# The empty overflow loop moved into the middle of the experts' block, and the final norm into its end

## The chip, the cores and the metric

One core of a Trainium2 chip. The time is device microseconds of one execution, as the median of several runs. Before the change it is 1548.34 us (three runs, 1543.15 to 1550.47).

## What is computed

One inference step of a two-layer decoder on 320 token rows (256 of a prompt, 64 of eight samples), width 1024, all in float32. Layer 0 is attention beside retention, layer 1 a diagonal state-space model (S5) with a GLU. Each layer ends in a mixture of experts, and a last RMSNorm gives `y`.

```python
def _rms(x, g):
    y = x * lax.rsqrt(jnp.mean(x * x, axis=-1, keepdims=True) + EPS)
    return y * g
# in each layer, 32 experts, two per token:
hb = xf[toks] @ w13[e]
y = (silu(hb[:, :512]) * hb[:, 512:]) @ w2[e]
h = h + y_first * w_first + y_second * w_second
# at the end
y_prompt, y_sample = _rms(hp, norm_f), _rms(hs, norm_f)
```

## The kernel before

The kernel is a row of blocks. Each engine has its own instruction stream, and at a block's end all engines meet (the border, which the trace puts on the line of the `with nc.Block()`: L1750 for the experts, L2136 for S5, L2421 for GLU, L246 for a norm). h, the residual, stays on the chip as `k.h`, in three tiles of 128, 128 and 64 rows.

`experts_phase` (L1634) runs once per layer. Each expert has 32 token slots, and four experts make a quad. Its weights are three units of 2 MB (two halves of `w13`, then `w2`), and a ring of 9 slots holds three experts. SP runs far ahead: it loads unit n into the slot of unit n - 9 once that one is used. `first_used`, `gate_up` and `y_done`, counted by TensorE, free the three slots of an expert in turn (L1754 to L1761). So expert 19's units 57, 58 and 59 go into the slots of expert 16.

For expert b, which is number i of quad q, TensorE runs: the gate and up products (L1695, 64 of them); at i = 0 the combination of the quad before (L1734, L1736), whose five results VectorE adds into h (L1927 to L1930); at i = 1 the gather of the next quad's token rows (L1719, 48 products); turns of the hidden rows (L1703); the down products (L1711), whose result ScalarE and VectorE copy out. At i = 0 VectorE then makes the one-hots for the next quad (L1904 to L1914), which the gather waits for. After the last expert the last quad is combined and added.

A token beyond an expert's 32 slots belongs to an overflow lot. `list_more`, in the middle of quad 1, counts the lots (`route["total"]`) and lists their experts. Behind the last expert, TensorE, ScalarE, VectorE and SP each run `more` (L1739):

```python
eng.wait_ge(listed, 1)
total = eng.value_load(route["total"][:], min_val=0, max_val=MORE)   # L1742
with eng.If(0 < total):                                              # L1743
    with eng.Fori(0, MORE_ROUNDS) as i:
        ... four lots a round, each behind an If of its own
```

A lot of TensorE's is a small expert: 24 gather products, 3 turns, 64, 8 and 16 products, 6 of the combination; VectorE's is 46 instructions. SP's loads the lot's weights into the slots of the last expert. With no lots the engine jumps over all four bodies.

In layer 0 SP issues two large loads for the S5 block from inside the experts' block: `s5_fs` (L2561) after expert 29's down products and `s5_cs` (L2563) after expert 30's. The S5 block begins with four small loads on SP (L2139 to L2142), a copy of parts of `s5_fs` on GpSimd (L2156), turns of `s5_fs` on TensorE (L2178) and layer 1's norm on ScalarE (L2285, L2288) and VectorE.

Behind layer 1's experts comes `final_norm`, a block of its own (`norm_phase`, L221): the gain's load (L254), the square-root table (L269), the squares of three tiles (L275), inverse of all (L294, L295), root (L278), three scalings (L300), three stores (L259).

Of the kernel before, what the change touches and what calls it, by code (L numbers as in the profile page):

```python
# [19 lines left out]
P = 128  # L20
D = 1024
# [28 lines left out]
QUADS = NE // QUAD  # L50
STRIPS, WIDE = 4, D // 4
# [1582 lines left out]
def experts_phase(k, li, route, ring, place, after=None):  # L1634
# [6 lines left out]
    spare = [ring.slot(UNITS * (NE - 1) + what) for what in range(UNITS)]  # L1641
    with k.phase() as ctx:
# [28 lines left out]
        m_added, m_own, passed, listed = k.sem("m_added"), k.sem("m_own"), k.sem("m_passed"), k.sem("e_listed")  # L1671
# [7 lines left out]
        PER_MORE = 21  # L1679

# [69 lines left out]
        with nc.Block() as block:  # L1750
            @block.sync
            def _(sp):
                for unit in range(RING, UNITS * NE):
# [12 lines left out]

                def load(b):
                    sp.wait_ge(m_y, b + 1)
                    e = sp.value_load(route["experts"][0:1, bass.ds(b, 1)], min_val=0, max_val=NE - 1)
                    for what in range(UNITS):  # L1770
                        sp.dma_start(spare[what], ring.source(e, what)).then_inc(m_ready, 16)

                more(sp, load)
                sp.sem_inc(passed, 1)
# [6 lines left out]
            def _(pe):  # L1781
# [13 lines left out]
                def combine(q):  # L1795
# [3 lines left out]
                    for m in range(NO):  # L1799
                        n = NO * q + m  # L1800
                        if n >= 2:
                            pe.wait_ge(added, n - 1)
                        combine_products(m, cps[n % 2], back[q % 2], y4[q % 2], P).then_inc(combed, 1)

                gather(0)
                for b in range(NE):
# [34 lines left out]
                def extra(b):  # L1841
                    pe.wait_ge(m_picked, b + 1)
                    gathers(pick[0], SLOT).then_inc(m_gathered, 1)
                    back_turns(mixw[0], SLOT).then_inc(m_back, 1)
                    pe.wait_ge(m_xcopied, b + 1)
                    pe.wait_ge(m_ready, 16 * UNITS * (b + 1))
                    x = xgT[0][:].rearrange("p c n -> p (c n)")[:, 0:KC * SLOT].rearrange("p (c n) -> p c n", c=KC)
                    gate_up_products(pe, x, spare, gu[0], 0)
                    gate_up_products(pe, x, spare, gu[0], 1).then_inc(m_gate_up, 1)
                    pe.wait_ge(m_hidden, b + 1)  # L1850
                    pe.wait_ge(m_bcopied, b + 1)
                    hidden_turns().then_inc(m_turned, 1)
                    pe.wait_ge(m_copied, b + 1)
                    down_products(spare[2]).then_inc(m_y, 1)
                    pe.wait_ge(m_ycopied, b + 1)
                    pe.wait_ge(m_bcopied, b + 1)
                    for m in range(NO):
                        if m >= 2:
                            pe.wait_ge(m_added, NO * b + m)
                        combine_products(m, cps[m % 2], back[0], y4[0], SLOT).then_inc(m_combed, 1)  # L1860

                more(pe, extra)

            @block.scalar
            def _(act):
# [3 lines left out]

                x_copy(0)  # L1870
# [18 lines left out]

                def extra(b):  # L1890
                    act.wait_ge(m_gate_up, b + 1)
                    S.activation(act_g[HI, :], gu[0][0:64, 0:WIDE], ACT.Silu).then_inc(m_silu, 1)

                more(act, extra)

            @block.vector
            def _(dve):
# [75 lines left out]

                one_hots(route["near"], P, 0)
# [4 lines left out]
                for b in range(NE):  # L1979
# [28 lines left out]

                def step(b):
                    for t in range(TILES):  # L2010
                        for j in range(2):
                            V.tensor_scalar(one[j][:, t, 0:SLOT], route["lane"][:, 0:SLOT], dmore[:, t, j:j + 1], None, ALU.is_equal
                                            ).then_inc(m_own, 1)
                    dve.wait_ge(m_own, PER_MORE * b + 6)
                    for t in range(TILES):
                        V.tensor_tensor(pick[0][:, t, 0:SLOT], one[0][:, t, 0:SLOT], one[1][:, t, 0:SLOT], ALU.add).then_inc(m_own, 1)
                        V.tensor_scalar(part[:, t, 0:SLOT], one[0][:, t, 0:SLOT], route["weight"][:, t, 0:1], None, ALU.mult
                                        ).then_inc(m_own, 1)
                    dve.wait_ge(m_own, PER_MORE * b + 12)
                    for t in range(TILES):  # L2020
                        V.scalar_tensor_tensor(out=mixw[0][:, t, 0:SLOT], in0=one[1][:, t, 0:SLOT], scalar=route["weight"][:, t, 1:2],
                                               in1=part[:, t, 0:SLOT], op0=ALU.mult, op1=ALU.add).then_inc(m_own, 1)
                    V.tensor_scalar(dmore[:], dmore[:], -float(SLOT), None, ALU.add).then_inc(m_own, 1)
                    dve.wait_ge(m_own, PER_MORE * b + 16)
                    dve.sem_inc(m_picked, 1)
                    dve.wait_ge(m_gathered, b + 1)
                    V.tensor_copy(xgT[0][:].rearrange("p c n -> p (c n)")[:, 0:KC * SLOT], xps[:, 0, 0:KC * SLOT]).then_inc(m_xcopied, 1)
                    dve.wait_ge(m_back, b + 1)
                    V.tensor_copy(back[0][0:SLOT, :], hps[0:SLOT, P:P + NTOK]).then_inc(m_bcopied, 1)
                    dve.wait_ge(m_silu, b + 1)  # L2030
                    V.tensor_tensor(by_turn(hid[HI, :]), columns(gu[0][HI, 0:WIDE]), columns(act_g[HI, :]), ALU.mult).then_inc(m_hidden, 1)
# [604 lines left out]
```

## Time and profile before

| | |
|---|---|
| median of the runs (us) | 1548.34 |
| the profiled execution (us) | 1549.27 |
| its span in the trace (us) | 1547.4 |
| TensorE busy | 1223.8 us, 79% |
| VectorE busy | 518.2 us, 33% |
| moved by DMA | 481.55 MB, 311 GB/s on average |

The span is what the trace covers; the time of an execution is a little longer. A row of the trace has a start in microseconds from the span's start, a duration, the engine (PE is TensorE, PEld its weight loads, DVE is VectorE, ACT is ScalarE, POOL is GpSimd, SP issues DMAs; a q behind the name is the engine's sequencer), the source line and the operation. Brackets hold the idle time before it and what ended that. Layer 0's experts lie from about 378 to 830 us, layer 1's from 1081 to 1533 us.

### The profile page before, as it was taken

The page shows a single profiled execution, that of the slowest core. Times are in us where ns is not written, and L with a number is a line of the kernel's source. Part 1 is how long each engine was busy: PE and PEld are TensorE (multiplying, and loading weights), DVE is VectorE, ACT ScalarE, POOL GpSimd, SP SyncE. Part 2 cuts the span into 40 slices and gives each one's busy share as a digit, 9 for nine tenths or more (in the row PEclk, how much of TensorE's full clock was granted, in tenths as well). Part 3 has the DMA queues.
Part 4 walks back from the last instruction along what each step waited for, and adds up shares of the span by engine and source line. Part 5 has one row for each costly group of instructions (what it writes and reads, how often), then busy time and mean ns, then how long its engine had stood idle before and what let it go on. Part 6 is the DMA issues. An engine that isn't in the chain of part 4 may idle for free. (4 is left out here: it accounts for less than half of the span.)

```text
span 1547.4 us, 25964 instructions
## 1 busy us (share of the span) xinstructions
PE 1223.8 (79%) x11231; PEld 705.8 (46%) x11231; DVE 518.2 (33%) x1266; ACT 227.5 (15%) x504; POOL 168.9 (11%) x143
## 2 busy tenths in 40 slices
PE   6999787987978777688655977977897777987964
PEld 4555464435544344354323556435553343553531
DVE  6215965033343223223113391143243123133122
ACT  2011033111111000000102254021110110100101
POOL 0899811000000000000002000000000000000000
PEclk9999987896998999869986797995998998778696
DMA  6454355961999999999996025830999999999993
GB/s 225 176 191 153 121 197 179 352 285 71 427 425 425 427 425 426 427 427 425 425 426 268 2 92 179 349 143 0 389 424 425 426 425 426 426 427 426 426 426 133
DMA packets 71884, 481.55 MB, mean 311 GB/s; under 512 B 13955, under 2 KB 32131, under 8 KB 46291
## 3 DMA queue, kind: packets, MB, share of 16 engines
q1 hardware_dynamic: 66338, 466.84, 73.5%
q0 software_dynamic: 2976, 11.08, 1.9%
q10 hardware_dynamic: 2448, 1.87, 0.5%
q8 instruction: 94, 1.54, 0.4%
q14 instruction: 28, 0.22, 0.0%
HBM read 465.38 MB, written 14.39 MB: 310 GB/s over the span
## 5 line engine op out<-in xcount | busy, mean ns | idle before, releaser
L1695 PE MATMUL gu<-arena,xgT_e 128*32 128x256 f32 x4096 | 278.0, 423 | 102.6 <-DMA arena<-in_moe_w 100.9
L1695 PEld LDWEIGHTS gu<-arena,xgT_e 128*32 128x32 f32 x4096 | 141.2, 121 | 227.9 <-DMA arena<-in_moe_w 93.0
L1711 PE MATMUL yps<-arena,hidT_e 128*32 128x256 f32 x2048 | 156.4, 457 | 42.6 <-DVE hidT_e L1990 35.0
L1719 PE MATMUL xps<-pick_e,token_rows 128*128 128x128 f32 (+1 forms) x768 | 178.8, 375 | 5.3 <-DVEq L1909 5.3
L1719 PEld LDWEIGHTS xps<-pick_e,token_rows 128*128 128x128 f32 (+1 forms) x768 | 136.1, 241 | 53.6 <-issue 29.9
L1984 DVE TENSOR_TENSOR hid_e<-gu,act_g_e 64x256 f32<-64x256 f32 x64 | 38.3, 599 | 299.9 <-ACT act_g_e L1881 298.6
L668 PE MATMUL z_ps<-win_ring,xT 128*128 128x384 f32 x384 | 131.4, 500 | 0.8 <-PEq L246 0.8
L1711 PEld LDWEIGHTS yps<-arena,hidT_e 128*32 128x32 f32 x2048 | 70.9, 126 | 96.0 <-DVE hidT_e L1990 49.7
L668 PEld LDWEIGHTS z_ps<-win_ring,xT 128*128 128x128 f32 x384 | 73.5, 195 | 51.7 <-issue 6.8
L1994 DVE COPY token_rows<-yps 32x256 f32<-32x256 f32 x64 | 26.6, 415 | 169.3 <-PE yps L1711 169.3
L1703 PE MATMUL hps<-ident,hid_e 32*64 32x32 f32 x1024 | 44.3, 227 | 46.9 <-DVE hid_e L1984 46.9
L1703 PEld LDWEIGHTS hps<-ident,hid_e 32*64 32x64 f32 x1024 | 37.0, 140 | 79.3 <-DVE hid_e L1984 65.9
L1881 ACT ACTIVATE act_g_e<-gu 64x256 f32<-64x256 f32 x64 | 24.0, 375 | 325.6 <-PE gu L1695 325.6
L1887 ACT COPY token_rows<-yps 32x256 f32<-32x256 f32 x64 | 23.3, 364 | 329.3 <-PE yps L1711 329.3
L1734 PE MATMUL comb<-token_rows,back_e 128*128 128x512 f32 x128 | 66.1, 649 | 2.0 <-DVE token_rows L1995 2.0
L2446 PE MATMUL glu_ps<-arena,token_rows 128*128 128x512 f32 x128 | 58.2, 617 | 7.5 <-PEq L2136 7.5
L1922 DVE COPY xgT_e<-xps 128x512 f32<-128x512 f32 x16 | 11.1, 692 | 156.5 <-PE xps L1719 156.5
L2156 POOL COPY s_cc<-arena 128x1024 f32<-128x1024 f32 x1 | 1.0, 1036 | 566.1 <-POOLq L1750 566.1
L1277 PE MATMUL op_acc<-arena,mixT 128*128 128x512 f32 (+1 forms) x144 | 56.7, 619 | 0.5 <-ACT mixT L1310 0.5
L1927 DVE TENSOR_TENSOR h<-comb,h 128x512 f32<-128x512 f32 x64 | 44.3, 692 | 17.5 <-PE comb L1734 16.2
L2446 PEld LDWEIGHTS glu_ps<-arena,token_rows 128*128 128x128 f32 x128 | 25.2, 199 | 40.1 <-issue 40.1
L1734 PEld LDWEIGHTS comb<-token_rows,back_e 128*128 128x128 f32 x128 | 22.0, 199 | 40.3 <-DVE h L1927 21.2
(392 smaller groups left out, 1253.9 us busy)
## 6 DMA issues: line engine op xcount, KB each, us to landing
arena<-in_moe_w SPq DMA_DIRECT2D x192, 2048.0 KB, 38.2
win_ring<-in_w_in_even SPq DMA_DIRECT2D x12, 1536.0 KB, 10.8
arena<-in_s_w_glu SPq DMA_DIRECT2D x4, 2048.0 KB, 11.1
arena<-in_w_out_even SPq DMA_DIRECT2D x4, 1536.0 KB, 12.1
scratch_s_cs<-w_cs POOLq DMA_DIRECT2D x8, 576.0 KB, 4.3
arena<-scratch_s_cs SPq DMA_DIRECT2D x1, 4608.0 KB, 35.9
scratch_s_fs<-token_rows POOLq DMA_DIRECT2D x8, 512.0 KB, 3.0
arena<-scratch_s_fs SPq DMA_DIRECT2D x1, 4096.0 KB, 36.1
```

Of the source, the lines that this page charges most:

```text
L668: last = nc.tensor.matmul(zp[:, t, n % 2, 0:NB], k.xT[:, c, P * t:P * (t + 1)], wr[:, r, c, :], start=c == 0, stop=c == KC - 1)
L1277: last = nc.tensor.matmul(out, mixT[:, c, P * t:P * t + ROWS[t]], wo[:, c, half * 512:(half + 1) * 512], start=c == 0, stop=c == KM - 1)
L1695: last = nc.tensor.matmul(out[STRIP[q], 0:WIDE], x[:, c, :], units[half][:, at:at + WIDE], start=c == 0, stop=c == KC - 1)
L1703: last = nc.tensor.matmul(hps[64 * q:64 * q + 64, j * SLOT:(j + 1) * SLOT], hid[strip, 64 * j:64 * j + 64], k.ident[strip, strip], start=T ...
L1711: last = nc.tensor.matmul(yps[STRIP[q], 0:WIDE], hidT[:, j, :], w2[:, at:at + WIDE], start=j == 0, stop=j == 3)
L1719: last = nc.tensor.matmul(xps[:].rearrange("p a b -> p (a b)")[:, c * n:(c + 1) * n], xn[0:r, t, c * P:(c + 1) * P], rows_of[0:r, t, 0:n], ...
L1734: return nc.tensor.matmul(to[:], lhs, y[0:n, half * 512:(half + 1) * 512], start=True, stop=True)
L1881: S.activation(act_g[HI, :], gu[b % 2][0:64, 0:WIDE], ACT.Silu).then_inc(silu, 1)
L1927: V.tensor_tensor(h_part(t, half), to[:], h_part(t, half), ALU.add).then_inc(made, 1)
L1984: V.tensor_tensor(by_turn(hid[HI, :]), columns(gu[b % 2][HI, 0:WIDE]), columns(act_g[HI, :]), ALU.mult).then_inc(hidden, 1)
L1994: own.inc(V.tensor_copy(y4[q % 2][STRIP[i], 0:WIDE], yps[STRIP[0], 0:WIDE]))
L2446: last = nc.tensor.matmul(acc[:, m % 2, part, :], zT[:, c, P * t:P * (t + 1)], wg[2 * half + part][:, c, :], start=c == 0, stop=c == KC - 1)
```

## The change

The empty or full loop over overflow lots moves from behind the last expert to behind expert 16's down products (`MORE_AT`), in both layers and on all four engines. The lots use the slots of expert 16, so SP passes the loop before it loads unit 57, and then waits until TensorE has left the loop (`m_left`). On VectorE it stands between expert 16's copies and the one-hots for quad 5. In layer 1 the final norm's steps are put into the experts' block: a memset at its start, the gain's load behind the last weight load into work space that is no longer used, the square-root table behind ScalarE's last copy, and square, inverse, root, scaling and store tile by tile as h's tiles are complete. The block of its own is gone. The bodies of the lots keep their work, with other buffers.

```diff
+MORE_AT = 16
-    spare = [ring.slot(UNITS * (NE - 1) + what) for what in range(UNITS)]
+    spare = [ring.slot(UNITS * MORE_AT + what) for what in range(UNITS)]
+    more_q = MORE_AT // QUAD
@@ SP
                 for unit in range(RING, UNITS * NE):
                     e, what = divmod(unit - RING, UNITS)
+                    if e == MORE_AT and what == 0:
+                        more(sp, load)
+                        sp.wait_ge(m_left, 1)
...
                 if after:
                     after(sp, y_done)
-                sp.wait_ge(y_done, NE)
...
-                more(sp, load)
-                sp.sem_inc(passed, 1)
+                if final:
+                    sp.wait_ge(mixed, QUADS)
+                    sp.dma_start(f_gain, final["gain"].partition_broadcast(P)).then_inc(f_gained, 16)
+                    for t in range(TILES):
+                        sp.wait_ge(f_normed, t + 1)
+                        sp.dma_start(final["rows"][t], xn[0:ROWS[t], t, :]).then_inc(f_stored, 16)
+                    sp.wait_ge(f_stored, 16 * TILES)
@@ TensorE
                     down_products(units[2]).then_inc(y_done, 1)
+                    if b == MORE_AT:
+                        pe.sem_inc(m_y, 1)
+                        more(pe, extra)
+                        pe.sem_inc(m_left, 1)
                 combine(QUADS - 1)
-                pe.sem_inc(m_y, 1)
...
-                more(pe, extra)
@@ ScalarE
+                if final:
+                    act.wait_ge(f_blank, 1)
                 x_copy(0)
...
-                more(act, extra)
+                    if b == MORE_AT:
+                        more(act, extra)
+                if final:
+                    S.activation(f_root[:, 3:4], f_ss[:, 3:4], ACT.Sqrt)
+                    for t in range(TILES):
+                        act.wait_ge(added, NO * (QUADS - 1) + min(2 * t + 2, NO))
+                        S.activation(xn[0:ROWS[t], t, :], k.h[0:ROWS[t], t, :], ACT.Square,
+                                     accum_out=f_ss[0:ROWS[t], t:t + 1]).then_inc(f_squared, 1)
+                        act.wait_ge(f_inverted, t + 1)
+                        S.activation(f_root[:, t:t + 1], f_ms[:, t:t + 1], ACT.Sqrt).then_inc(f_rooted, 1)
@@ VectorE
-                def add_all(q):
+                def add_all(q, final=None):
...
+                        if final and m == NO - 1:
+                            f_invert(0)
                         adds(cps[n % 2], m, added)
...
+                def f_invert(t):
+                    dve.wait_ge(f_squared, t + 1)
+                    own.do(V.tensor_scalar(f_ms[:, t:t + 1], f_ss[:, t:t + 1], 1.0 / D, EPS, ALU.mult, ALU.add))
+                    V.reciprocal(f_ms[:, t:t + 1], f_ms[:, t:t + 1]).then_inc(f_inverted, 1)
+                def f_scale(t):
+                    r = ROWS[t]
+                    dve.wait_ge(f_gained, 16)
+                    dve.wait_ge(f_rooted, t + 1)
+                    V.scalar_tensor_tensor(out=xn[0:r, t, :], in0=k.h[0:r, t, :], scalar=f_root[0:r, t:t + 1],
+                                           in1=f_gain[0:r, :], op0=ALU.mult, op1=ALU.mult).then_inc(f_normed, 1)
+                if final:
+                    V.memset(f_ss[:], 1.0).then_inc(f_blank, 1)
                 one_hots(route["near"], P, 0)
...
+                        if b == MORE_AT:
+                            dve.wait_ge(added, NO * more_q)
+                            V.tensor_scalar(dmore[:], route["dest"][:], -float(SLOT * NE), None, ALU.add).then_inc(m_own, 1)
+                            dve.sem_inc(m_added, 1)
+                            more(dve, step)
                         one_hots(dsh[:, q + 1], P, (q + 1) % 2)
...
-                add_all(QUADS - 1)
-                dve.wait_ge(added, NO * QUADS)
-                own.do(V.tensor_scalar(dmore[:], route["dest"][:], -float(SLOT * NE), None, ALU.add))
-                dve.sem_inc(m_added, 1)
...
-                more(dve, step)
+                add_all(QUADS - 1, final)
+                if final:
+                    f_scale(0)
+                    f_invert(1)
+                    f_invert(2)
+                    f_scale(1)
+                    f_scale(2)
```

`program` drops `final_norm(k)` and hands `final` (the gain and the three output rows) to layer 1's `experts_phase`.

## Rows read from the trace of the kernel before

**Rows 1.** The page: span; the costliest group of instructions (busy us, mean ns, idle before, releaser)

```profile
span 1547.4 us, 25964 instructions
...
L1695 PE MATMUL gu<-arena,xgT_e 128*32 128x256 f32 x4096 | 278.0, 423 | 102.6 <-DMA arena<-in_moe_w 100.9
```

**Rows 2.** Busy time by stretch: engines' us (count), granted clock, DMA share, GB/s

```profile
1260.00:1320.00 60.00, 44.17 (x479) 23.70 (x475) 14.60 (x38) 4.97 (x14) 0.00 (x0) 0.80 1.01 426
```

**Rows 3.** Lines L1743, L1750: count, duration ns min/median/max, first and last start

```profile
L1743 PEldq COMPARE_BRANCH  x2: 3385/4888/6390, 828.2 to 1531.2; - x2
L1743 DVEq COMPARE_BRANCH  x2: 72/72/72, 831.2 to 1534.0; - x2
...
L1750 PEldq DRAIN  x2: 15/47/79, 834.7 to 1534.7; - x2
L1750 DVEq DRAIN  x2: 60/66/72, 837.8 to 1534.6; - x2
```

**Rows 4.** Timeline, end of layer 0's experts: start us, us, what, [idle before <-releaser]

```profile
829.26 0.69 DVE L1930 TENSOR_TENSOR h<-comb,h 64x512 f32<-64x512 f32 x1
...
838.10 1.28 ACT L2285 ACT_TABLE_LOAD   x1 [16.45 <-PEq L1750]
...
841.15 1.57 PEld L2178 LDWEIGHTS s_ps<-ident,arena 128*128 128x128 f32 x8 [13.53 <-issue]
```

**Rows 5.** Timeline, VectorE across the border from GLU to layer 1's experts

```profile
1063.69 1.26 DVE L1904 TENSOR_SCALAR work_e<-lane,near 128x128 f32<-128x128 f32 x6 [0.32 <-PEq L2421]
```

**Rows 6.** Timeline of SP, the two loads for the S5 phase

```profile
792.42 0.43 SPq L2561 DMA_DIRECT2D arena<-scratch_s_fs  x1
805.11 0.32 SPq L2563 DMA_DIRECT2D arena<-scratch_s_cs  x1
```

**Rows 7.** The page, DMA issues: count, KB each, median us from issue to landing

```profile
arena<-scratch_s_cs SPq DMA_DIRECT2D x1, 4608.0 KB, 35.9
...
arena<-scratch_s_fs SPq DMA_DIRECT2D x1, 4096.0 KB, 36.1
```

**Rows 8.** Timeline, behind experts 16 and 17, layer 0 then layer 1

```profile
600.06 1.25 DVE L1904 TENSOR_SCALAR work_e<-lane,dsh_e 128x128 f32<-128x128 f32 x6
...
606.77 8.52 PE L1719 MATMUL xps<-pick_e,token_rows 128*128 128x128 f32 x48
...
629.52 1.93 PE L1695 MATMUL gu<-arena,xgT_e 128*32 128x256 f32 x32 [2.97 <-DMA arena<-in_moe_w]
...
1303.11 1.24 DVE L1904 TENSOR_SCALAR work_e<-lane,dsh_e 128x128 f32<-128x128 f32 x6
...
1311.41 15.06 PE L1719 MATMUL xps<-pick_e,token_rows 128*128 128x128 f32 x48
...
1366.80 2.39 PE L1695 MATMUL gu<-arena,xgT_e 128*32 128x256 f32 x32 [2.42 <-DMA arena<-in_moe_w]
```

**Rows 9.** Weight loads of L1376 issued from 585 to 600 us

```profile
L1376 SPq DMA_DIRECT2D arena<-in_moe_w x3: 328/328/328, 587.1 to 599.3; - x3
...
DMA to landing us min/median/max: 39.9/42.3/43.6
```

**Rows 10.** Timeline, end of layer 1's experts and the final norm

```profile
1528.69 0.69 DVE L1927 TENSOR_TENSOR h<-comb,h 128x512 f32<-128x512 f32 x1 [1.01 <-PE comb L1734]
...
1532.34 0.69 DVE L1930 TENSOR_TENSOR h<-comb,h 64x512 f32<-64x512 f32 x1
...
1534.91 1.28 ACT L269 ACT_TABLE_LOAD   x1 [10.23 <-PEq L1750]
...
1536.45 1.06 ACT L275 ACTIVATE xn_nf<-h 128x1024 f32<-128x1024 f32 x1
1537.41 0.19 ACT L275 ACTIVATION_READ_ACCUMULATOR xn_nf<-h 128x1 f32 x1
...
1539.70 0.17 DVE L294 TENSOR_SCALAR ss_nf<-ss_nf 128x4 f32<-128x4 f32 x1 [4.66 <-ACT xn_nf L275]
...
1540.36 3.67 DVE L300 SCALAR_TENSOR_TENSOR xn_nf<-h,rstd_nf,gain_nf 128x1024 f32<-128x1024 f32 x3 [0.27 <-ACT rstd_nf L278]
```

More of the change, by code:

```diff
@@ L1631, in choose, with experts_phase @@
         own.inc(V.tensor_copy(route["cnt"][:], self.turn[:, 0, 0:NE]))
-def experts_phase(k, li, route, ring, place, after=None):
+def experts_phase(k, li, route, ring, place, after=None, final=None):
     nc = k.nc
@@ L1679, in experts_phase @@
         PER_MORE = 21
+        if final:
+            f_gain = work[:, 0:D]
+            f_ss, f_ms, f_root = (sb("final_" + n, [P, 4]) for n in ("ss", "ms", "root"))
+            f_blank, f_gained, f_squared, f_inverted, f_rooted, f_normed, f_stored = (k.sem("f_" + n) for n in
+                "blank gained squared inverted rooted normed stored".split())
         def h_part(t, half):
@@ L1752, in _, with load @@
             def _(sp):
+                def load(b):
+                    sp.wait_ge(m_y, b + 1)
+                    e = sp.value_load(route["experts"][0:1, bass.ds(b, 1)], min_val=0, max_val=NE - 1)
+                    for what in range(UNITS):
+                        sp.dma_start(spare[what], ring.source(e, what)).then_inc(m_ready, 16)
                 for unit in range(RING, UNITS * NE):
                     e, what = divmod(unit - RING, UNITS)
+                    if e == MORE_AT and what == 0:
+                        more(sp, load)
+                        sp.wait_ge(m_left, 1)
                     if what == 0:
@@ L1803, in combine, with extra @@
                         combine_products(m, cps[n % 2], back[q % 2], y4[q % 2], P).then_inc(combed, 1)
+                def extra(b):
+                    pe.wait_ge(ycopied_v, MORE_AT + 1)
+                    pe.wait_ge(ycopied_a, MORE_AT + 1)
+                    pe.wait_ge(added, NO * more_q)
+                    pe.wait_ge(m_picked, b + 1)
+                    gathers(pick[mb], SLOT).then_inc(m_gathered, 1)
+                    back_turns(mixw[mb], SLOT).then_inc(m_back, 1)
+                    pe.wait_ge(m_xcopied, b + 1)
+                    pe.wait_ge(m_ready, 16 * UNITS * (b + 1))
+                    x = xgT[mb][:].rearrange("p c n -> p (c n)")[:, 0:KC * SLOT].rearrange("p (c n) -> p c n", c=KC)
+                    gate_up_products(pe, x, spare, gu[0], 0)
+                    gate_up_products(pe, x, spare, gu[0], 1).then_inc(m_gate_up, 1)
+                    pe.wait_ge(m_hidden, b + 1)
+                    pe.wait_ge(m_bcopied, b + 1)
+                    hidden_turns().then_inc(m_turned, 1)
+                    pe.wait_ge(m_copied, b + 1)
+                    down_products(spare[2]).then_inc(m_y, 1)
+                    pe.wait_ge(m_ycopied, b + 1)
+                    pe.wait_ge(m_bcopied, b + 1)
+                    for m in range(NO):
+                        if m >= 2:
+                            pe.wait_ge(m_added, NO * b + m)
+                        combine_products(m, cps[m % 2], back[mb], y4[mb], SLOT).then_inc(m_combed, 1)
                 gather(0)
@@ L2002, in _ @@
                         list_more()
-                add_all(QUADS - 1)
-                dve.wait_ge(added, NO * QUADS)
-                own.do(V.tensor_scalar(dmore[:], route["dest"][:], -float(SLOT * NE), None, ALU.add))
-                dve.sem_inc(m_added, 1)
[L2009 to L2031, printed above, removed]
-                    dve.wait_ge(m_turned, b + 1)
-                    V.tensor_copy(hidT[:].rearrange("p j n -> p (j n)"), hps[:, 0:P]).then_inc(m_copied, 1)
-                    dve.wait_ge(m_y, b + 2)
-                    for s in range(STRIPS):
-                        V.tensor_copy(y4[0][0:SLOT, WIDE * s:WIDE * (s + 1)], yps[STRIP[s], 0:WIDE]).then_inc(m_own, 1)
-                    dve.wait_ge(m_own, PER_MORE * b + 20)
-                    dve.sem_inc(m_ycopied, 1)
-                    for m in range(NO):
-                        dve.wait_ge(m_combed, NO * b + m + 1)
-                        dve.wait_ge(m_added, NO * b + m + 1)
-                        t, half = OUTS[m]
-                        if t < 2:
-                            V.tensor_tensor(h_part(t, half), cps[m % 2][:], h_part(t, half), ALU.add).then_inc(m_added, 1)
-                        else:
-                            V.tensor_tensor(h_part(2, 0), cps[m % 2][0:64, :], h_part(2, 0), ALU.add).then_inc(m_own, 1)
-                            V.tensor_tensor(h_part(2, 1), cps[m % 2][64:128, :], h_part(2, 1), ALU.add).then_inc(m_added, 1)
@@ L2577, in program @@
                 glu_phase(k, zT, glu, ahead, freed, place, route)
-            experts_phase(k, 1, route, ring, place)
-        final_norm(k)
+            yp = outs["y_prompt"].rearrange("b (t p) d -> t p (b d)", p=P)
+            final = {"gain": ins["norm_f"], "rows": [yp[0], yp[1], outs["y_sample"].rearrange("n t d -> (n t) d")]}
+            experts_phase(k, 1, route, ring, place, final=final)
 INPUTS = ("x_prompt", "x_sample", "cache_v", "state_ret", "page_table",
```

79 lines of the change are left out of this document (47 added, 32 removed).

## The prediction

> **What bounds the kernel now.** I read the page first: the span is 1547.4 us, and the costliest group, the gate and up products of line 1695, has 102.6 us of idle time before it, nearly all of it ended by a weight load [rows 1]. Then the table by stretch: inside the experts' blocks the DMA share is 1.01 and 426 GB/s move, while TensorE is busy 44.17 us of 60 [rows 2]. So the 32 experts of a layer are paced by the weight stream. Work that TensorE or VectorE do late there costs nothing until the stream itself pauses, and a gain has to come from places where the stream is not the limit: the two ends of the experts' blocks.
>
> The same page shows how many overflow lots there are. Line 1695 issues 64 products per expert; 2 layers of 32 experts make 4096, and 4096 stand there [rows 1]. No lot overflows, so before and after alike the loop is only entered, found empty and jumped over. The change moves the jump, not work.
>
> **What the jump costs today.** Four engines run it at the end of each block. On TensorE the branch takes 6.39 us in layer 0 (from 828.2 until its drain at 834.7) and 3.39 us in layer 1 (1531.2 to 1534.7). VectorE's branch itself takes 0.07 us, yet in layer 0 its drain comes at 837.8, 6.5 us later, and in layer 1 after 0.5 us [rows 3]. In layer 0 the last addition into h ends at 829.26 + 0.69 = 829.95, and the next block begins at 838.10 [rows 4]. For a border without such a jump there is one row: from GLU to the experts VectorE is idle 0.32 us [rows 5]. So 8.15 - 0.32 = 7.8 us of layer 0's border belong to the jump, with the last engine, VectorE, setting the end.
>
> By the Trainium skill (Runtime: NRT & Kernel Launch, Instruction fetch mechanics) a taken branch whose target is outside the prefetched pages has to fetch the target's page by DMA before it goes on. The trace agrees as far as it goes: TensorE's branch crosses four bodies of 121 products and costs microseconds, more so with the S5 loads still moving. The rule speaks against this change, since the jump now stands where the stream is full; what it would make of the time is the third rival below.
>
> **Part 1, the border of layer 0: -7.8 us.** Nothing but the additions is left at the end, so the S5 block can begin at 829.95 + 0.32 = 830.3 instead of 838.1. Is something else late then? The S5 block's first TensorE and GpSimd work needs the 4 MB of `s5_fs`: issued at 792.42 [rows 6], landed 36.1 us later [rows 7], at 828.5. That is 1.8 us early. `s5_cs` lands at 805.11 + 35.9 = 841.0 [rows 6, 7], but only products far into the block read it. The four small loads at the block's start queue behind it on SP and land no earlier than now; their first reader, GpSimd's skip table, is needed late. From there on every load is triggered by work in the block, so the shift lasts to the end. Bounds: 7.8 at most; none if TensorE is still held until 841.15, where it starts now with no releaser shown [rows 4]. I take 7.8, because TensorE then comes from straight code and the border row of that kind is 0.32 us.
>
> **Part 2, the end of layer 1: -4.6 us.** Today: last addition ends at 1532.34 + 0.69 = 1533.03; jump and border until 1534.91, where the table load (1.28 us) starts; three squares of 1.15 us each by start (1536.45 to 1537.60); inverse and root for all tiles between 1539.70 and 1540.36 (0.66 us, about 0.4 inverse and 0.25 root); three scalings in 3.67 us, ending at 1544.03 [rows 10]. After: the table load moves behind ScalarE's last copy, beside TensorE's last combination, and is free; if ScalarE were late it would cost its 1.28. Tile 0 of h is complete at 1528.69 + 0.69 = 1529.4 [rows 10], its square at 1530.6, hidden behind the next additions. VectorE inverts tile 0 ahead of the fifth addition pair: +0.4, so the additions end at 1533.45. Root 0 and square 1 run on ScalarE beside them. Then on VectorE scaling 0 (1.2) to 1534.7, inverse 1 to 1535.1, root 1 on ScalarE to 1535.35, and only now square 2, since ScalarE stands in the wait for inverse 1: to 1536.5. Inverse 2 to 1536.9, scalings 1 and 2 (2.45) to 1539.35. Gain 1544.03 - 1539.35 = 4.7, less about 0.1 for the memset put ahead of the layer's one-hots, which ScalarE's first copy also waits for: 4.6. The stores behind it keep their length. The gain load is issued once SP has sent the last weight load; it moves from 1534.9 to some 50 us earlier, lands behind those weights, and is read only at 1533.45, so it is hidden; if it were not, it would cost a few us. Bounds: 3.1 (no overlap but the jump, the border and the table load saved) to 5.8 (square 2 hidden as well).
>
> **Part 3, the jump in mid-layer: 0, covered.** After expert 16's down products TensorE, VectorE, ScalarE and SP each pass the empty loop. No row shows that jump under a full stream. The near bound is what layer 0's border shows, 6.39 us on TensorE and 7.8 us from last work to drain on VectorE [rows 3, 4]; below, the 3.39 us of the quiet border; above, the time a queued load waits, some 40 us [rows 9]. I take 6.4 and 7.8, since loads were moving there too.
> - VectorE stands ahead of quad 5's one-hots, which begin at 600.06 and 1303.11 [rows 8]. With 7.8 us more, and 2.0 us for the first two steps, the picks are ready at 609.9 and 1312.9. TensorE's gather, which waits for them, starts now at 606.77 and 1311.41 [rows 8]: 3.1 and 1.5 us late. Its own 6.4 us lie beside this, not on top.
> - The lateness meets the next waits for the stream: 2.97 us at 629.52 and 2.42 us at 1366.80 [rows 8]. There TensorE is back in step, but for 0.1 us in layer 0.
> - SP no longer sends unit 57 (expert 19's first third) after expert 16's first use, but after TensorE's release, with 58 and 59 held behind it. In layer 0 that load now goes at 587.1 and lands 39.9 us or more later [rows 9], at 627.0 or after. One unit takes 4.9 us (2048 KB at 426 GB/s), so the stream needs it from 622.1 on. Expert 16's products are over when VectorE has copied them (600.06); with 6.4 us for the branch and 0.9 allowed for reading the count, TensorE has passed by 607.4. That leaves some 15 us; the load then waits less in the queue and lands when it did.
> - The moved `dmore` and its wait for additions that VectorE has already made are 0.2 us in the same cover. If the cover were gone, part 3 would cost up to 7.8 us a layer.
>
> **Sum.** 7.8 + 4.6 = 12.4 us off. The profiled execution took 1549.27 us, so 1536.9 for it; the median of the runs is 0.93 lower, 1548.34, which gives 1535.9: **1536 us**.
>
> **The rivals.**
> - *Layer 0's border gives little.* TensorE may be held at 841.15 by its code or by traffic that drains only at 841.0. For it: 3 us between the block's start and TensorE's, with no releaser [rows 4]. Against: `s5_fs` is there at 828.5, and ScalarE's norm, which runs first, doesn't need TensorE. Then 1 us or so is won there: 1548.3 - 4.6 - 1 = 1543.
> - *The mid-layer lateness reaches the path.* A second late code page behind the branch doubles the stall, and a slow gather (15.06 against 8.52 us for the same 48 products, [rows 8]) lengthens it. Against: the stream's queue is 40 us deep. If 3 to 6.4 us a layer stay, the total is 1542 to 1549; no change.
> - *The fetch waits like a queued load.* Then TensorE stands about 40 us at expert 16, SP with it, and the stream runs dry from 622 to 641 in layer 0, and as long in layer 1: 1536 + 38 = 1574, slower. It decides from a stall of 26 us on, where twice the excess over 20 us eats the 12.4. Against: with two large loads queued, 6.39 us was the branch's whole time [rows 3].
>
> By the Trainium skill (DMA: Bandwidth & Descriptors, Queues, rings and completion order) each DMA engine takes packets from the queues in turn, so a code page waits for packets, not for the whole queue ahead; that speaks against the last case. No run here shows it under the full weight stream; by it part 3 stays hidden and the sum is the forecast.
>
> **How the numbers follow.** Forecast 0.64, first rival 0.17, second 0.12, third 0.07. About 0.5% (7.7 us) is what a measurement of this kernel can tell from no change; that is 1540.6 and below. The forecast lies there save for a few hundredths; of the first rival a tenth, of the second a third: 0.68 faster. No change 0.24; slower 0.08. The forecast's own range is 1532 to 1540 (the bounds of part 2 and the spread of the runs, 1543.15 to 1550.47). With the first rival and most of the second, 1531 to 1545.5 holds 8 in 10; the third is left out.
>
> **What would show it.** Right: the S5 block begins about 0.4 us after layer 0's last addition; a TensorE branch of 3 to 10 us behind expert 16; the DMA share still 1.0 in the stretches around it; the square-root table loaded before the last additions; the last scaling some 6 us after the additions. Wrong: a slice behind expert 16 with the DMA share well under 1; TensorE in the S5 block idle long after the block's start; a last scaling that waits for the gain.

## The result and the profile after

The changed kernel takes 1530.6 us in the median (four runs, 1529.90 to 1533.03); the kernel before takes 1546.11 beside it (four runs, 1543.15 to 1550.47). The ratio is 0.99, 95% interval 0.9871 to 0.993. It is faster, as forecast, but by 15.5 us where 12.4 had been worked out, and it lies 0.4 us under the low end of the range, 1531.0.

The page and the table by stretch of the changed kernel (columns as in [rows 1, 2]), once around the moved jump:

```profile
span 1527.7 us, 25962 instructions
...
L1703 PE MATMUL gu<-arena,xgT_e 128*32 128x256 f32 x4096 | 284.0, 430 | 123.5 <-DMA arena<-in_moe_w 105.2
```

```profile
600.00:610.00 10.00, 3.78 (x45) 1.84 (x40) 3.08 (x14) 0.73 (x2) 0.00 (x0) 0.66 1.00 420
...
1290.00:1300.00 10.00, 1.93 (x14) 0.68 (x15) 3.52 (x15) 0.00 (x0) 0.00 (x0) 0.63 1.01 419
```

There are 4096 gate and up products as in [rows 1]: no lot ran. TensorE loses most of a slice behind expert 16, and the DMA share stays at 1.00. The branch itself (line 1751 now, the view of [rows 3]), and the chain of waits in layer 1 with start, length and what:

```profile
L1751 PEldq COMPARE_BRANCH  x2: 6302/6398/6495, 600.4 to 1287.6; - x2
L1751 DVEq COMPARE_BRANCH  x2: 72/72/72, 602.1 to 1289.2; - x2
```

```profile
1288.24 6.18 issue
1294.43 1.93 PE gu L1703 x14
1296.36 4.25 issue
1300.61 5.96 PE gu L1703 x50
```

TensorE's branch takes 6.4 us under the full stream, what the old one took at layer 0's border [rows 3]. In layer 1 a second stop of 4.25 us follows after 14 of expert 17's 64 products.

The border of layer 0, in the timeline (columns as in [rows 4]):

```profile
828.63 0.69 DVE L1956 TENSOR_TENSOR h<-comb,h 64x512 f32<-64x512 f32 x1
829.59 0.32 SPq L2188 DMA_DIRECT2D s_a<-scratch_s_a  x1
829.61 1.28 ACT L2334 ACT_TABLE_LOAD   x1 [6.83 <-PEq L1758]
...
829.64 1.04 POOL L2205 COPY s_cc<-arena 128x1024 f32<-128x1024 f32 x1 [557.22 <-DMA arena<-scratch_s_fs]
```

The block begins 0.29 us behind the last addition (8.15 before, [rows 4]). GpSimd's first copy was released by the landing of `s5_fs`, at the very moment that the block began: that load is what is late next.

The final norm, same view:

```profile
1512.08 1.28 ACT L1914 ACT_TABLE_LOAD   x1
...
1518.16 0.69 DVE L1956 TENSOR_TENSOR h<-comb,h 64x512 f32<-64x512 f32 x1
...
1518.77 1.27 DVE L2053 SCALAR_TENSOR_TENSOR token_rows<-h,final_root_e,work_e 128x1024 f32<-128x1024 f32 x1
...
1520.34 0.20 ACT L1920 ACTIVATE final_root_e<-final_ms_e 128x1 f32<-128x1 f32 x1 [1.51 <-DVE final_ms_e L2047]
1520.45 1.04 ACT L1917 ACTIVATE token_rows<-h 64x1024 f32<-64x1024 f32 x1
...
1521.61 0.15 DVE L2046 TENSOR_SCALAR final_ms_e<-final_ss_e 128x1 f32<-128x1 f32 x1 [1.31 <-ACT token_rows L1917]
...
1521.88 2.47 DVE L2053 SCALAR_TENSOR_TENSOR token_rows<-h,final_root_e,work_e 128x1024 f32<-128x1024 f32 x2
```

The table load lies beside TensorE's last combination, square 2 stands behind root 1 as foreseen, and the last scaling ends 5.50 us behind the last addition, where it was 11.00 [rows 10].

**By stage.** Lengths between landmarks of each timeline, in us: layer 0's experts (first gate product to last addition), border, S5 block, these three together, GLU block, layer 1's experts, last addition to last scaling. The kernels other than before and after are those of the experiments below. Layer 0's experts and S5 trade time (453.6 with 118.5, 450.0 with 121.7), so they are read together.

| kernel | experts 0 | border | S5 | together | GLU | experts 1 | norm |
|---|---|---|---|---|---|---|---|
| before | 451.3 | 8.15 | 121.6 | 581.1 | 104.0 | 451.4 | 11.0 |
| before_again | 451.4 | 7.62 | 122.1 | 581.1 | 104.0 | 448.0 | 11.3 |
| layer1_new | 451.6 | 7.77 | 121.8 | 581.2 | 104.1 | 451.4 | 5.5 |
| after | 450.7 | 0.29 | 118.3 | 569.3 | 101.7 | 451.3 | 5.5 |
| after_again | 453.6 | 0.29 | 118.5 | 572.4 | 101.8 | 451.3 | 5.5 |
| layer0_new | 450.0 | 0.29 | 121.7 | 571.9 | 102.1 | 448.1 | 11.2 |
| after_noloop | 450.8 | 0.28 | 121.1 | 572.2 | 102.0 | 448.3 | 5.5 |
| before_noloop | 450.7 | 0.82 | 120.6 | 572.1 | 102.0 | 448.2 | 9.9 |
| pe_jump_x5 | 463.8 | 0.29 | 119.9 | 584.0 | 103.9 | 460.7 | 5.5 |

Two things stand here that the prediction doesn't have. S5 and GLU, which the change doesn't touch, are shorter. And an experts' block has more than one length with the same code (before and before_again: 451.4 and 448.0 in layer 1).

### The profile page after: what moved, and what is told of

Its sections match the earlier page's. It is cut to its first block and busy times, and to the rows that moved or that the text cites. A ratio compares the mean times of both kernels' runs of the same rounds, so it can differ in the third digit from the quotient of the medians.

```text
span 1527.7 us, 25962 instructions
## 1 busy us (share of the span) xinstructions
PE 1196.7 (78%) x11231; PEld 687.3 (45%) x11231; DVE 517.2 (34%) x1270; ACT 228.3 (15%) x506; POOL 167.1 (11%) x143
## 5 line engine op out<-in xcount | busy, mean ns | idle before, releaser
L1703 PE MATMUL gu<-arena,xgT_e 128*32 128x256 f32 x4096 | 284.0, 430 | 123.5 <-DMA arena<-in_moe_w 105.2
L1719 PE MATMUL yps<-arena,hidT_e 128*32 128x256 f32 x2048 | 150.4, 443 | 42.6 <-DVE hidT_e L2074 34.6
L1727 PE MATMUL xps<-pick_e,token_rows 128*128 128x128 f32 (+1 forms) x768 | 158.6, 343 | 5.4 <-DVEq L1935 5.4
L2068 DVE TENSOR_TENSOR hid_e<-gu,act_g_e 64x256 f32<-64x256 f32 x64 | 38.3, 598 | 316.1 <-ACT act_g_e L1903 314.8
L1727 PEld LDWEIGHTS xps<-pick_e,token_rows 128*128 128x128 f32 (+1 forms) x768 | 121.1, 216 | 47.7 <-issue 18.4
L1948 DVE COPY xgT_e<-xps 128x512 f32<-128x512 f32 x16 | 11.1, 692 | 136.4 <-PE xps L1727 136.4
## 6 DMA issues: line engine op xcount, KB each, us to landing
arena<-in_s_w_glu SPq DMA_DIRECT2D x4, 2048.0 KB, 10.6
arena<-in_w_out_even SPq DMA_DIRECT2D x4, 1536.0 KB, 12.4
arena<-scratch_s_fs SPq DMA_DIRECT2D x1, 4096.0 KB, 37.2
```

What stands on the lines that cost most here:

```text
L1703: last = nc.tensor.matmul(out[STRIP[q], 0:WIDE], x[:, c, :], units[half][:, at:at + WIDE], start=c == 0, stop=c == KC - 1)
L1719: last = nc.tensor.matmul(yps[STRIP[q], 0:WIDE], hidT[:, j, :], w2[:, at:at + WIDE], start=j == 0, stop=j == 3)
L1727: last = nc.tensor.matmul(xps[:].rearrange("p a b -> p (a b)")[:, c * n:(c + 1) * n], xn[0:r, t, c * P:(c + 1) * P], rows_of[0:r, t, 0:n], ...
L2068: V.tensor_tensor(by_turn(hid[HI, :]), columns(gu[b % 2][HI, 0:WIDE]), columns(act_g[HI, :]), ALU.mult).then_inc(hidden, 1)
```

## The experiments

**The two layers apart.** One kernel has layer 0 as changed and layer 1 with the final norm as before (layer0_new), one the reverse (layer1_new); the kernels before and after ran once more beside them.

`experts_phase_old` is the function of the kernel before.

```diff
@@ layer1_new
-                experts_phase(k, 0, route, ring, place, load_s5)
+                experts_phase_old(k, 0, route, ring, place, load_s5)
@@ layer0_new
-            experts_phase(k, 1, route, ring, place, final=final)
+            experts_phase_old(k, 1, route, ring, place)
+        final_norm(k)
```

> The kernel before, unchanged, for a second profile and a closer time. Theory (the two borders give the gain, 7.8 and 5.5 us; what is left of the 19.7 us between the two profiles is how long the S5 and GLU blocks happen to run): the time is the one of before, 1543 to 1550, and from execution to execution the S5 block (121.6 us in the profile of before) and the GLU block (104.0) move by 1 us or more; here they come out below those lengths. Rival (the S5 block is shorter because it starts while loads still move): the S5 block again takes 121.6 within 0.3, and after_again's 118.3 within 0.3.

> The changed kernel, unchanged, for a second profile and a closer time. Theory: 12.5 to 15 us below before on the same chip (7.8 for layer 0's border, 5.5 for the end, up to 2 from the blocks behind). Rival of a lasting gain in the S5 and GLU blocks: 17 to 20 us below. Either way TensorE's branch behind expert 16 again takes 6 to 7 us in both layers and layer 0's border 0.3 us.

> Layer 0 as changed, layer 1 and the final norm as before. Theory: 7.8 us less than before, perhaps 1 to 2 more behind it. Rival (layer 0's border is given back in the S5 block): within 2 us of before. Rival (a lasting gain in the S5 block of 3 us and more): 11 us and more below before.

> Layer 0 as before, layer 1 with the loop behind expert 16 and the final norm in its block. Theory: 5.5 us less than before, all of it behind layer 1's last addition. Rival (the mid-layer jump costs the stream time): under 4 us, with layer 1's experts, from the first gate product to the last addition, over 452 us long (451.4 before).

Measured: before_again 1547.85 us (ratio 1.0007, 0.9996 to 1.0018), after_again 1531.64 (0.9908, 0.9893 to 0.9923), layer0_new 1535.03 (0.9928, 0.9914 to 0.9943), layer1_new 1542.46 (0.9974, 0.9962 to 0.9987). By the ratios, against 1546.5 for before on that chip, layer 0's part gives 11.1 us and layer 1's 4.0; their sum, 15.1, lies near the two kernels' own 14.2 and 15.5. So the surplus is layer 0's: 11.1 for the 7.8 of the sum. Layer 1 gives 0.6 less than its 4.6, although its norm is 5.6 us shorter. The expectation for before_again failed: its S5 and GLU blocks came out no shorter than in before (122.1 and 104.0), so what is won behind the border lasts, as the rival of layer0_new had it (11 us and more). layer1_new lies between theory and rival: 4.0, with the experts at 451.4 as before.

**Without the loop.** In before_noloop and after_noloop the engines wait for the list of lots and go on; the loop over overflow lots is left out (these inputs have none).

```diff
             eng.wait_ge(listed, 1)
-            total = eng.value_load(route["total"][:], min_val=0, max_val=MORE)
-            with eng.If(0 < total):
...
```

> The kernel before with the loop over overflow lots left out on all engines (its lots would not be worked off; these inputs have none), nothing else changed. Theory (layer 0's border costs 7.5 us by itself, and the stall of TensorE there makes the S5 and GLU blocks 3.3 and 2.2 us longer through a lower clock and later loads): layer 0's border 0.3 us, S5 118 to 120 us, GLU 101.7 to 102.2, the end of layer 1 9.6 to 9.9 us from last addition to last scaling (11.0 before); 11 to 14 us less than before. Rival (S5 and GLU are shorter for another reason, the code's new place): S5 121.8, GLU 104.0, 9 us less.

> The changed kernel with the loop over overflow lots left out on all engines (its lots would not be worked off; these inputs have none). Theory (the jump behind expert 16, 6.4 us on TensorE and a second stall behind it, is covered by the weight stream): same time as the changed kernel, 1530 to 1532.5. Rival (part of the jump reaches the path in each layer): 3 to 8 us less than the changed kernel, with experts' blocks of under 449 us.

Measured: 1534.77 us (0.9927, 0.9899 to 0.9955) and 1528.79 (0.9894, 0.9872 to 0.9917), with 1547.08 for before. The old place of the loop costs some 11 to 12 us: 9.0 in experts, border and S5 together, 2.0 in GLU, and 1.1 at the end of layer 1 (9.9 for 11.0). This shows that the gain of layer 0 comes from the jump's leaving the border. The new place costs about 2 us (against 1530.6 and 1531.64): layer 1's experts take 448.3 us without the loop.

**More jumps in mid-layer.** The empty loop stands three (shown) and five times on TensorE behind expert 16.

```diff
-                        more(pe, extra)
+                        for _ in range(3):
+                            more(pe, extra)
```

> The changed kernel with the empty loop three times in a row on TensorE behind expert 16, once on the other engines. TensorE stands there about 3 x 6.4 + 4 = 23 us, and SP's next load goes out some 20 us after expert 16's products. Theory (the cover ends at a stall of about 20 us, where the ring of nine slots runs dry): 0 to 5 us above the changed kernel, in all. Rival (the cover is only the waits for the stream seen in the trace, 3 to 6 us): each further jump costs its 6.4 us in both layers, 26 us above the changed kernel.

> The changed kernel with the loop five times on TensorE behind expert 16. With three, the stalls came to about 20 us and the time to 1535.8, some 4 to 5 us above one. Five are 32 to 35 us of branches a layer. Theory (cover of some 15 to 20 us, past which each microsecond is lost): 14 us more a layer than with three, so about 1536 + 28 = 1564, with a range of 1556 to 1570, and a slice behind expert 16 with the DMA share well under 1. Rival (the stream's queue of 40 us covers it, as the third case of the prediction has it from 26 us on, 2 x 7 us): about 1545 to 1550.

Measured: 1535.81 us (0.9928, 0.9901 to 0.9955) and 1554.28 (1.0064, 1.0041 to 1.0086). Two stretches of each in layer 0 by the table (pe_jump_x3 first), and TensorE's first products behind the jumps, of pe_jump_x3 in layer 0 and of pe_jump_x5 in both layers:

```profile
610.00:620.00 10.00, 0.00 (x0) 0.00 (x0) 2.33 (x10) 0.00 (x0) 0.00 (x0) 0.50 0.98 399
620.00:630.00 10.00, 7.16 (x73) 4.18 (x74) 0.60 (x1) 0.38 (x1) 0.00 (x0) 0.64 0.83 334
```

```profile
610.00:620.00 10.00, 0.00 (x0) 0.00 (x0) 0.00 (x0) 0.00 (x0) 0.00 (x0) 0.50 0.87 359
620.00:630.00 10.00, 0.00 (x0) 0.00 (x0) 0.00 (x0) 0.00 (x0) 0.00 (x0) 0.50 0.13 46
```

```profile
622.85 5.74 PE L1703 MATMUL gu<-arena,xgT_e 128*32 128x256 f32 x64 [21.19 <-issue]
```

```profile
631.09 5.58 PE L1703 MATMUL gu<-arena,xgT_e 128*32 128x256 f32 x64 [31.77 <-issue]
...
1335.69 6.55 PE L1703 MATMUL gu<-arena,xgT_e 128*32 128x256 f32 x64 [30.92 <-issue]
```

With three the share of the stream just begins to fall, and the time is 4 to 5 us above one jump, inside the expected 0 to 5; with five it is 0.13 for a whole slice, and TensorE is idle for 31.8 and 30.9 us. The excess over 20 us, 11.8 and 10.9, makes 22.7; the time rose by 22.6 to 23.7 (against 1531.64 and 1530.6; 24 to 25 by the ratios), of which GLU's 103.9 in place of 101.8 is 2. The last down products start 11.2 and 9.7 us later than in after_again, which by the idle time leaves a cover of 20.6 and 21.2. So the cover is about 20 us a layer, as the third rival took it. My figure for five jumps, 1564, took 14 us more a layer than with three; it was 10.6 (31.8 less 21.2).

**ScalarE's order in the norm.** Squares 1 and 2 stand ahead of roots 1 and 2.

```diff
                         S.activation(xn[0:ROWS[t], t, :], k.h[0:ROWS[t], t, :], ACT.Square,
                                      accum_out=f_ss[0:ROWS[t], t:t + 1]).then_inc(f_squared, 1)
-                        act.wait_ge(f_inverted, t + 1)
-                        S.activation(f_root[:, t:t + 1], f_ms[:, t:t + 1], ACT.Sqrt).then_inc(f_rooted, 1)
+                        if t == 0:
+                            f_sqrt(0)
+                    f_sqrt(1)
+                    f_sqrt(2)
```

> The changed kernel with ScalarE's last steps in another order: square 0, root 0, squares 1 and 2, then roots 1 and 2. Theory (square 2 stands behind the wait for inverse 1, so VectorE is idle 1.3 us before inverse 2): from last addition to last scaling 4.2 us in place of 5.5. Rival (VectorE's scalings alone set the end): 5.2 to 5.5 us. The time of an execution moves by 1.3 us at most, below what the runs can tell.

> The kernel of norm_order once more, the neighbour of warm_half. Theory and rival agree: 1530 to 1532; layer 1's last scaling 4.26 us behind the last addition. If the clock of the last products splits the blocks, its layer 1 block is 448.1 or 451.4, and its time goes with that.

Measured: 1530.98 us (0.9903, 0.9876 to 0.9931), again 1529.35 (0.9888, 0.9872 to 0.9905). The last scaling ends 4.26 and 4.27 us behind the last addition (5.50): the 1.24 us are shown in the stage, and are too few to be told in the medians.

**Who is late in layer 1?** In sp_free SP neither passes the loop nor waits for TensorE's release; in pe_straight TensorE has no loop. Each thus leaves out one engine's part of the work on overflow lots.

```diff
@@ sp_free
-                    if e == MORE_AT and what == 0:
-                        more(sp, load)
-                        sp.wait_ge(m_left, 1)
@@ pe_straight
-                        more(pe, extra)
+                        pe.wait_ge(listed, 1)
```

> The changed kernel, but SP neither passes the empty loop nor waits for TensorE's release, so it sends the units 57 to 59 as the slots of expert 16 come free; the other three engines keep the loop. The question is what makes layer 1's experts' block 451.3 us with the jump and 448.2 us without. Theory A (the hold on SP: three units sent late in a bunch thin the stream): the block falls to about 448.2 and the median to about 1528. Theory B (TensorE's stall behind the branch, 6 us and then 4 us more): the block stays at 451.3 and the median at 1530.5 to 1531.6. Theory C (VectorE's jump makes the gather late, and TensorE meets the stream later): also 451.3.

> The changed kernel, but TensorE goes straight on behind expert 16 (it only waits for the list of lots, which is long there) while SP, ScalarE and VectorE keep the loop and SP still waits for TensorE's release. Theory B (TensorE's own stall costs layer 1's 3 us): layer 1's experts' block falls from 451.3 to about 448.2 us and the median from about 1531 to about 1528.5. Theories A (the hold on SP) and C (VectorE's late one-hots): it stays at 451.3 and about 1531. If SP's hold costs only because TensorE's release comes late, this and the kernel in which SP isn't held both fall to 448.

Measured: 1533.52 us (0.993, 0.9904 to 0.9955) and 1530.85 (0.9908, 0.9888 to 0.9928), and layer 1's experts take 451.4 us in both. sp_free's runs (1530.37 to 1536.88) are too wide to tell its median from the changed kernel's. By the expectations theories A and B fall and C, VectorE's jump, was not tested by itself; but the rows show that the length has two causes. The last down products start, counted from the layer's first gate product, at 438.8 to 438.9 us in four kernels without a jump in layer 1, at 439.3 in the before shown and in pe_straight (there TensorE, not the stream, came last), at 440.1 to 440.4 in after, after_again, layer1_new, sp_free and both norm_order, at 441.7 in pe_jump_x3. So TensorE's stall, and not the hold on SP, makes the stream's end 1 to 1.5 us late (pe_straight keeps VectorE's jump too, and has 439.3). What follows on those products depends on the clock. First the end of pe_straight, then of after_noloop, timelines of TensorE:

```profile
1508.72 2.83 PE L1719 MATMUL yps<-arena,hidT_e 128*32 128x256 f32 x32 [0.39 <-DVE hidT_e L2074]
1512.52 5.69 PE L1742 MATMUL comb<-token_rows,back_e 128*128 128x512 f32 x8 [0.97 <-DVE token_rows L2079]
```

```profile
1508.64 1.93 PE L1719 MATMUL yps<-arena,hidT_e 128*32 128x256 f32 x32 [1.28 <-DMA arena<-in_moe_w]
1511.55 3.89 PE L1742 MATMUL comb<-token_rows,back_e 128*128 128x512 f32 x8 [0.98 <-DVE token_rows L2072]
```

The same two groups take 8.5 us in one and 5.8 in the other; the granted clock of the block's last 12 us is 0.72 and 1.00.

**Filling TensorE's gaps at the end.** Products of 128x512 into a part of PSUM that nobody reads, in the last three experts' gaps of both layers, on top of norm_order; warm_half has half of them or fewer.

```diff
+                def filler(b, n):
+                    for _ in range(n if b >= NE - 3 else 0):
+                        nc.tensor.matmul(xps[:, 0], xgT[(QUADS - 1) % 2][:, 0], xgT[(QUADS - 1) % 2][:, 0:4].rearrange("p c n -> p (c n)"),
+                                         start=True, stop=True)
...
+                    filler(b, 4)
                     ring.wait(pe, UNITS * b)
...
```

> The changed kernel with ScalarE's order as in norm_order, and with filler products in both layers: for the last three experts TensorE runs ten products of 128x512 each (about 0.49 us each at the high clock, 0.98 at the low one) into an unread part of PSUM, in the gaps where it waits for the stream. The question is whether the experts' blocks of 450.5 to 454 us (layer 0) and 451.3 to 451.5 (layer 1) are long because the last 12 us, which no load hides, run at a granted clock of 0.67 to 0.97, where blocks of 448.0 to 448.3 had 1.00. Theory: with the gaps filled the clock stays up, the last down products and the combination take 1.93 and 3.89 us, both blocks come to 448 to 449.5, and the median to 1525 or so (1523.5 to 1527). Rival (the fillers lie on the path, or the stream itself is what ends late): blocks of 450 and more, median 1529 to 1533.

> As warm_end with less than half the fillers: a 128x512 product of float32 took 0.98 us at the high clock there, so an expert's gaps get four or five of them (two ahead of its first third, one ahead of the second, one ahead of the turns, one ahead of the down products but for the last expert): 4 to 5 us in some 8 us of gaps. Theory (the clock of the last 12 us is what splits the blocks): granted clock near 1.00 there, blocks of 448 to 449.5 us, and a median 1.5 to 5 us under that of norm_order_again. Rival (the last products come late for another reason, or the fillers still delay them): blocks of 450.5 and more, median at norm_order_again's or above.

Measured: warm_end 1541.36 us (0.9974, 0.9961 to 0.9987): a filler took 0.98 us at a granted clock of 1.00, twice what I had taken, and the last down products came 6 to 8 us late. warm_half 1529.48 (0.9875, 0.9858 to 0.9892). The last 12 us of its layer 1 in the table by stretch, and its end in TensorE's timeline:

```profile
1508.00:1520.28 12.28, 8.25 (x62) 3.14 (x60) 6.09 (x13) 4.75 (x10) 0.00 (x0) 1.00 0.08 33
```

```profile
1510.76 1.93 PE L1719 MATMUL yps<-arena,hidT_e 128*32 128x256 f32 x32 [1.27 <-DMA arena<-in_moe_w]
1513.68 3.90 PE L1742 MATMUL comb<-token_rows,back_e 128*128 128x512 f32 x8 [0.98 <-DVE token_rows L2094]
```

The granted clock is 1.00, that is the 2.4 GHz level; both groups take their shortest time in both layers, and the blocks are 449.7 and 449.8 us. In norm_order_again beside it they are 450.0 and 451.3, with a granted clock of 0.95 and 0.86. In layer 0 both groups are at their shortest there too; in layer 1 the down products take 3.60 us, and that is the block's 1.5. So the clock behind the last load lengthens the block: shown in layer 1. Yet the median did not move (1529.48 against 1529.35); the 1.5 us expected at least were not found. In the two profiles the work ahead of layer 0's experts, which no edit touches, takes 378.3 and 375.6 us (375.2 to 379.9 in all sixteen), more than the 1.5; where they go in the runs is open.

## Why the prediction was right and wrong

**Part 1, the border: right in itself, wrong behind it.** The border fell from 8.15 to 0.29 us; 7.8 was the term. The step that failed is "From there on every load is triggered by work in the block, so the shift lasts to the end": S5 and GLU were taken at their old length, and both became shorter. With the old border, experts, border and S5 together take 581.1 to 581.2 us (three of three profiles), with the new one 571.8 to 572.9 in ten profiles (569.3 in the after shown; the two kernels whose edits delay the experts, pe_jump_x5 and warm_end, are left aside): about 8.9 less, of which the border itself is 7.3 to 7.9. How long S5 takes goes with TensorE's granted clock. In after and after_noloop its first product there starts 451.05 and 451.07 us behind the layer's first gate product, and S5 takes 118.3 and 121.1 us. The table by stretch for about the same products, in after and then in after_noloop:

```profile
829.60:871.10 41.50, 33.54 (x464) 23.64 (x465) 14.45 (x21) 15.99 (x28) 9.29 (x8) 0.75 0.19 71
```

```profile
828.78:872.70 43.92, 36.26 (x466) 25.67 (x467) 14.43 (x21) 16.01 (x29) 9.29 (x8) 0.69 0.18 69
```

TensorE is busy 33.54 us at a clock of 0.75 and 36.26 at 0.69, which is most of the difference. In four of the ten profiles the wait for `s5_fs` also sets the S5 block's start of work, 0.7 to 1.7 us behind the border, as in layer0_new:

```profile
828.79 1.09 PE L2645 MATMUL s_ps<-ident,arena 128*128 128x128 f32 x8 [3.44 <-DMA arena<-scratch_s_fs]
```

Its load landed 38.3 us after its issue there, 37.2 in after; the working gave it 1.8 us of slack by 36.1 [rows 7], and that slack is gone. No run takes clock and load apart for the 1.1 us beyond the 7.8.

GLU adds some 2 us. The table by stretch for S5's first and GLU's last microseconds, in before and then in after (GLU's from 88.1 us behind its start in both):

```profile
838.10:846.50 8.40, 4.26 (x18) 3.59 (x19) 3.51 (x6) 6.70 (x13) 8.31 (x7) 0.50 0.29 57
...
1047.80:1063.70 15.90, 8.91 (x54) 7.12 (x50) 7.87 (x51) 2.65 (x6) 0.00 (x0) 0.50 0.00 0
```

```profile
829.60:838.00 8.40, 3.35 (x18) 2.85 (x19) 3.50 (x6) 6.68 (x13) 6.94 (x6) 0.63 0.77 310
...
1036.00:1049.60 13.60, 6.58 (x50) 5.77 (x48) 7.85 (x50) 2.66 (x6) 0.00 (x0) 0.63 0.00 0
```

About as many products take 8.91 us of TensorE at a granted clock of 0.50 (the 1.2 GHz level throughout) and 6.58 at 0.63, in the routing at GLU's end, where nothing else covers them. S5's first 18 differ likewise (4.26 us at 0.50, 3.35 at 0.63). GLU takes 103.9 to 104.1 us in the three profiles with the old border and in pe_jump_x5, 101.7 to 102.2 in all others. The border's code alone does not decide it: pe_jump_x5 has the new border, but its experts end later, and its GLU takes 103.9 us again, at 0.50 from 88.1 us on. GLU is long in the four profiles that reach it 581 us or more behind layer 0's first gate product, and short in the twelve that reach it by 576. So GLU's length goes with when it is reached; why the clock comes out so is not shown. With 8.9 and 2.1, layer 0 gives 11.0; layer0_new measured 11.1.

**Part 2: right in its mechanism, 1 us too small.** 11.0 to 11.3 became 5.5, a gain of 5.5 to 5.8 where 4.6 was taken and 5.8 was the bound. The mis-sized terms are the small handoffs: inverse 0 delayed the additions by 0.24 us, not 0.4, an inverse took 0.3, and the scalings of tiles 1 and 2 began 0.27 us behind the start of inverse 2. Square 2's place behind root 1 was right; norm_order prices it at 1.24 us.

**Part 3: nearly right.** The branch cost the 6.4 us that were taken, the DMA share stayed at 1.0, and layer 0 shows no cost. The second stop, which the second rival puts down to "a second late code page", did come in layer 1 (4.25 us). It is there in six of the eight profiles with a single jump of TensorE in layer 1 (3.2 to 4.25 us); in all six a 16 KB packet of the instruction queue moves within it (in after at 1298.06), which fits a code page but does not prove one. Some 1 to 1.5 us reach the stream's end there, of the rival's 3 to 6.4. The second stop is not needed for that: warm_half has none, and its last down products, waiting for the stream, start at 440.3. The sum as measured: 11.0 and 5.6 less 1.2 gives 15.4 (15.5 and 14.2 in two comparisons).

**The rivals and the range.** The first fell: TensorE was not held by its code. The third's arithmetic was borne out by pe_jump_x5 and its premise refuted by the branch. By the Trainium skill (Runtime: NRT & Kernel Launch, Instruction fetch mechanics) a far branch waits for its target's page; the trace agrees: on the pages the instruction queue (q8) has 89 packets in pe_straight, 93 in after, 101 in pe_jump_x3 and 108 in pe_jump_x5, some two of 16 KB for each of TensorE's jumps. The first jump behind expert 16 took 5.9 to 6.7 us in the eleven profiles that have it, a repeated one 4.0 to 7.0, and not a queued load's 40.

The time is 5.4 us under the forecast for two reasons. The gain was 3.1 us larger, which is part 1 (3.2; parts 2 and 3 nearly cancel). The other 2.2 are the base: 1548.34 was the median of three runs, and with a fourth it is 1546.11 (1546.5 of 23 runs beside before_again). Neither alone would have left the range, whose low end, 1531.0, was 5 us under the forecast. Part 1 had 7.8 "at most"; its bound should have held that a border also sets when the blocks behind it are reached, which here changed the clock that they got.

## What to carry to other kernels

Code that is jumped over belongs where a long queue of loads covers it: here a branch of 6.4 us cost 8 us at a border and about 1 us in mid-stream, and about 20 us of idle TensorE in each layer cost 4 to 5 us in all. When a border is shortened, ask which load is then late (its slack is the bound), and treat the blocks behind it as able to change by two or three per cent with TensorE's clock (here S5 by 2.8 us of 121, GLU by 2.1 of 104). Read each stage in two profiles of one kernel before a difference of 3 us is put down to an edit.

## What was not expected of the hardware

- The same products behind the last load take 5.8 or 8.5 us by the granted clock, and this gives an experts' block two or three lengths with one code (448.0 and 451.4 us in layer 1 of the kernel before; 2.8 of the 3.4 us lie behind the start of the last down products).
- With fillers in TensorE's gaps the granted clock was 1.00 to the end of the block, in both layers of both kernels that have them.
- VectorE's branch over its bodies took 0.07 us, yet its next instruction came 5.77 us later with no releaser shown, ScalarE's branch 0.05 us; TensorE's took 6.4 us and in layer 1 a further stop of 4.25 us came 14 products on.
